# Norm boundaries of a two-block transformer kernel: squares summed by VectorE, the first weight unit in a place of its own, the root taken off later

### What does this kernel compute?

```python
def rmsnorm(x, w):
    xf = x.astype(jnp.float32)
    y = xf * lax.rsqrt(jnp.mean(xf * xf, axis=-1, keepdims=True) + EPS)
    return (y * w.astype(jnp.float32)).astype(x.dtype)
...
    for i in range(DEPTH):          # even: differential attention + SSD; odd: sliding window
        x = x + layer(rmsnorm(x, norm[j]), ...)
    return rmsnorm(x, final_norm)
```

### What does the change do?

The sum of squares: each norm gets eight tiles of its own for the squares; ScalarE writes four during the boundary and four in the stage behind it, and VectorE sums them in three additions of 128x2048, 128x1024 and 128x512 after its first cut of the next stage. GpSimd keeps only the power of the root (and the cuts and multiplications that are no part of a norm). The first weight unit of four boundaries has buffers of its own, and its halves are cut ahead of the boundary. The root is made in a later unit, and banks are read from the fourth step on where `hold=3`. The memory query is no longer divided by its root; the root is a scale of the attention's exponent, and the second query unit is interleaved with the attention. In the feed-forward the root goes into the up half on VectorE, not into the silu on GpSimd. At the end the root comes from a power and two spreads in place of a logarithm and an exponential. 48 small products instead of 18 are made ahead of the first load, and two blocks of the program become one.

```diff
         last_read = {}
+        own_place = {}
+
+        def cut_to(u):
+            return own_place.get(u) or (cut_hi[:, u % CUT, :], cut_lo[:, u % CUT, :])
 
         def cut_high(act, u):
 
             act.wait_ge(raw_loaded[u % RAW], 16 * (u // RAW + 1))
             if u in last_read:
                 act.wait_ge(*last_read[u])
-            elif u - CUT >= first_unit[0]:
+            elif u not in own_place and u - CUT >= first_unit[0]:
                 act.wait_ge(weights_used, u - CUT + 1)
-            act.activation(cut_hi[:, u % CUT, :], raw[:, u % RAW, :], ACT.Copy).then_inc(hi_ready, 1)
+            act.activation(cut_to(u)[0], raw[:, u % RAW, :], ACT.Copy).then_inc(hi_ready, 1)
 
...
         class Setup(Part):
-            WARM = 18
+            WARM = 48
...
             def high(self, act):
                 k = self.did_high
                 self.did_high += 1
                 act.wait_ge(*self.ready(k))
-                act.activation(self.to[0][:, k, :], xf[:, k, :], ACT.Copy, scale=col(self.gain, k)).then_inc(self.out_hi, 1)
-                if k >= 2:
-                    act.wait_ge(self.summed, max(k - 2, 1))
-                act.activation(self.square_at(k), xf[:, k, :], ACT.Square, scale=D ** -0.5).then_inc(self.squared, 1)
+                act.activation(self.to[0][:, k, :], xf[:, k, :], ACT.Copy, scale=self.gain_col(k)).then_inc(self.out_hi, 1)
+
+            def square(self, act):
+                k = self.did_square
+                self.did_square += 1
+                act.activation(self.squares[:, k, :], xf[:, k, :], ACT.Square, scale=D ** -0.5).then_inc(self.squared, 1)
 
...
+            def first_high(self, act):
+                cut_high(act, self.first)
+
+            def first_low(self, dve):
+                cut_low(dve, self.first)
+
...
+                    self.first_low(dve)
                 while self.did_low < KD:
                     self.low(dve)
 
-            def add_square(self, pool, k):
-                pool.wait_ge(self.squared, k + 1)
-                if k > 1:
-                    pool.wait_ge(self.summed, k - 1)
-                pool.tensor_tensor(total_row, self.square_at(0) if k == 1 else total_row, self.square_at(k), ALU.add)\
-                    .then_inc(self.summed, 1)
-
-            def root(self, pool):
+            def add_tiles(self, dve, tiles, to, summed):
+
+                dve.tensor_tensor(tiles[:, 0:4, :], tiles[:, 0:4, :], tiles[:, 4:8, :], ALU.add).then_inc(summed, 1)
+                dve.wait_ge(summed, 1)
+                dve.tensor_tensor(tiles[:, 0:2, :], tiles[:, 0:2, :], tiles[:, 2:4, :], ALU.add).then_inc(summed, 1)
+                dve.wait_ge(summed, 2)
+                dve.tensor_tensor(to, tiles[:, 0, :], tiles[:, 1, :], ALU.add).then_inc(summed, 1)
+
+            def add_squares(self, dve):
+                dve.wait_ge(self.squared, KD)
+                self.add_tiles(dve, self.squares, total_row, self.summed)
+
+            def add_eps(self, dve):
+                a = self.at_s
+                dve.wait_ge(self.totalled, 1)
+                dve.tensor_scalar(ms[:, a:a + NT], ps[:, self.sum_bank, 0:NT], self.eps, None, ALU.add).then_inc(self.mean, 1)
+
+            def pool(self, pool):
                 pool.wait_ge(self.mean, 1)
                 a = self.at_s
                 pool.tensor_tensor(rs[:, a:a + NT], ms[:, a:a + NT], neg_half[:, 0:NT], ALU.pow).then_inc(self.rooted, 1)
 
...
-                    self.late_low(pool)
-
-            def late_low(self, pool):
-                for k in range(KD):
-                    pool.wait_ge(self.late_hi, k + 1)
-                    pool.tensor_tensor(h_lo[:, k, :], self.later(k), h_hi[:, k, :].bitcast(F32), ALU.subtract)\
-                        .then_inc(self.late_lo, 1)
-
...
             def beside_pe(self, pe, unit, k):
                 if (unit, k) == self.total_after:
-                    pe.wait_ge(self.summed, KD - 1)
-                    self.total(pe, total_row, 0)
+                    pe.wait_ge(self.summed, 3)
+                    self.total(pe, self.sum_bank, total_row, 0)
                 if (unit, k) == self.row_after:
                     pe.wait_ge(self.rooted, 1)
                     self.spread(pe, self.row_bank, self.at_s)
 
+            def rest_of_squares(self, act):
+                while self.did_square < KD:
+                    self.square(act)
+
+            def copy_row(self, act):
+                act.wait_ge(self.rowed, 1)
+                act.activation(root_row, ps[:, self.row_bank, :], ACT.Copy).then_inc(self.row_out, 1)
+
+            def high_late(self, act, k):
+                act.wait_ge(self.scaled, k + 1)
+                act.activation(h_hi[:, k, :], self.later(k), ACT.Copy).then_inc(self.late_hi, 1)
+
+            def scale_late(self, dve, k):
+                dve.wait_ge(self.row_out, 1)
+                dve.scalar_tensor_tensor(self.later(k), xf[:, k, :], self.gain_col(k), root_row,
+                                         ALU.mult, ALU.mult).then_inc(self.scaled, 1)
+
+            def low_late(self, dve, k):
+                dve.wait_ge(self.late_hi, k + 1)
+                dve.tensor_tensor(h_lo[:, k, :], self.later(k), h_hi[:, k, :].bitcast(F32), ALU.subtract)\
+                   .then_inc(self.late_lo, 1)
+
             def beside_act(self, act, f):
-                if f == 1:
-                    act.wait_ge(self.rowed, 1)
-                    act.activation(root_row, ps[:, self.row_bank, :], ACT.Copy).then_inc(self.row_out, 1)
-                if self.later and f in (2, 3):
-                    for k in range(4 * f - 8, 4 * f - 4):
-                        act.wait_ge(self.scaled, k + 1)
-                        act.activation(h_hi[:, k, :], self.later(k), ACT.Copy).then_inc(self.late_hi, 1)
+                if f == 0:
+                    self.rest_of_squares(act)
+                if f == 2:
+                    self.copy_row(act)
+                if self.later and 3 <= f < 7:
+                    for k in (2 * f - 6, 2 * f - 5):
+                        self.high_late(act, k)
 
             def beside_dve(self, dve, f):
                 if f == 0:
-                    dve.wait_ge(self.totalled, 1)
-                    a = self.at_s
-                    dve.tensor_scalar(ms[:, a:a + NT], ps[:, self.sum_bank, 0:NT], self.eps, None, ALU.add)\
-                       .then_inc(self.mean, 1)
-                if self.later and f in (2, 3):
-                    for k in range(4 * f - 8, 4 * f - 4):
...
+                if f == 1:
+                    self.add_eps(dve)
+                if self.later and 4 <= f < 8:
+                    for k in (2 * f - 8, 2 * f - 7):
+                        self.low_late(dve, k)
+                if self.later and 3 <= f < 7:
+                    for k in (2 * f - 6, 2 * f - 5):
+                        self.scale_late(dve, k)
...
+            def due(self, i):
+
+                return max(self.last_unit[i] + 1, self.hold)
...
-            def root(self, pool):
+            def pool(self, pool):
                 for i, a in enumerate((self.at_s, self.at_x)):
                     pool.wait_ge(self.mean, i + 1)
...
             def beside_act(self, act, f):
-                if f == 3:
+                if f == 0:
+                    self.rest_of_squares(act)
+                if f == 1:
+                    for k in range(KD):
+                        act.activation(self.later(k), xf[:, k, :], ACT.Square, scale=w_first_root[:, k:k + 1])\
+                           .then_inc(self.squared_w, 1)
+                if f == 4:
                     act.wait_ge(self.rowed, 2)
                     act.activation(root_row, ps[:, self.row_bank, :], ACT.Copy).then_inc(self.row_out, 1)
                     act.activation(root_x_row, ps[:, self.sum_bank, :], ACT.Copy).then_inc(self.row_out, 1)
...
-        norm_q = Norm("norm_q", EPS_B, "norm_mem_q", halves("fourth", ARENA + 16384, ARENA + 20480, KD), out_m.ready,
-                      START["mem_q"], after=out_m)
-        norm_q.row_after = (1, 3)
-        fill_q = Projection("mem_q", "mem_q", [("F",)] * 2, [("dve", "scaled", mem_q[:, j, :], 0.125) for j in range(2)],
-                            norm=norm_q, early=2)
-        run(turn_o, up, out_m, norm_q, fill_q)
...
+        class QueryNorm(Norm):
+
+
+            def beside_pe(self, pe, unit, k):
+                pass
+
+            def beside_act(self, act, f):
+                if f == 0:
+                    self.rest_of_squares(act)
+
+            def beside_dve(self, dve, f):
+                if f == 0:
+                    self.add_squares(dve)
+
...
+        first_q = Projection("mem_q", "mem_q", [("F",)], [("act", "copy", mem_q[:, 0, :], 0.125)], norm=norm_q, early=1)
+        fill_q = Projection("mem_q2", "mem_q2", [("F",)], [("dve", "copy", mem_q[:, 1, :], 0.125)], banks=(6,))
+        fill_q.right = norm_q.to
 
...
+            def root(self, i):
```

(131 more changed lines are left out.)

316 lines of the change are left out of this document (156 added, 160 removed).

### What did one profiled run look like?

The page is one execution under the profiler, slowest core; times in us unless marked ns, Lnnn a source line. Parts: engine busy times, 40 slices in busy tenths (PEclk is TensorE's granted clock), DMA queues, the critical chain, the costliest instruction groups (busy, mean ns, idle before and its releaser), DMA issues. The chain is left out here.

```text
span 1629.2 us, 21176 instructions
## 1 busy us (share of the span) xinstructions
PE 1546.8 (95%) x7930; PEld 1275.1 (78%) x7930; DVE 874.2 (54%) x1641; ACT 691.3 (42%) x1423; POOL 391.6 (24%) x231
## 2 busy tenths in 40 slices
PE   8999999999999999988999999899987999999997
PEld 6788878888787888876888777778866788888886
DVE  5322289857734677635754477847565443434223
ACT  4323356566423376533435545543253332323124
POOL 3201044255303022211212232313254111111002
PEclk9999999999999999998999999999999999999998
DMA  5226256311322421022441111313211323232321
GB/s 196 91 96 176 95 149 158 91 53 47 108 91 91 139 75 40 30 89 77 136 126 54 64 66 53 104 40 104 91 52 40 103 91 103 91 103 91 102 92 65
DMA packets 49860, 149.18 MB, mean 92 GB/s; under 512 B 6560, under 2 KB 8992, under 8 KB 49632
## 3 DMA queue, kind: packets, MB, share of 16 engines
q1 hardware_dynamic: 43840, 136.34, 26.0%
q10 hardware_dynamic: 5920, 11.51, 2.4%
HBM read 126.98 MB, written 2.10 MB: 79 GB/s over the span
## 5 line engine op out<-in xcount | busy, mean ns | idle before, releaser
L230 ACT ACTIVATE cut_hi<-raw 128x1024 fp32r<-128x1024 f32 x228 | 241.5, 1059 | 633.9 <-PE ps L247 628.6
L235 DVE TENSOR_TENSOR cut_lo<-raw,cut_hi 128x1024 fp32r<-128x1024 f32 x168 | 213.6, 1272 | 372.4 <-ACT cut_hi L230 370.6
L247 PE MATMUL ps<-h_hi,cut_hi 128*128 128x512 f32 (+1 forms) x952 | 379.9, 399 | 17.0 <-POOL cut_lo L235 7.6
L249 PE MATMUL ps<-h_hi,cut_lo 128*128 128x512 f32 (+1 forms) x952 | 371.8, 391 | 0.0
L248 PE MATMUL ps<-h_lo,cut_hi 128*128 128x512 f32 (+1 forms) x952 | 371.6, 390 | 0.0
L235 POOL TENSOR_TENSOR cut_lo<-raw,cut_hi 128x1024 fp32r<-128x1024 f32 x60 | 145.9, 2432 | 419.8 <-ACT cut_hi L230 419.8
L247 PEld LDWEIGHTS ps<-h_hi,cut_hi 128*128 128x128 f32 x952 | 180.2, 189 | 65.4 <-issue 12.8
L249 PEld LDWEIGHTS ps<-h_hi,cut_lo 128*128 128x128 f32 x952 | 180.0, 189 | 38.3
L248 PEld LDWEIGHTS ps<-h_lo,cut_hi 128*128 128x128 f32 x952 | 180.3, 189 | 33.3
L3464 POOL TENSOR_TENSOR scr<-scr,big_row 128x512 f32<-128x512 f32 x22 | 39.2, 1782 | 194.7 <-ACT scr L3430 194.7
L1124 PEld LDWEIGHTS ps<-arena,scr 128*128 128x128 f32 x464 | 62.7, 192 | 17.4 <-issue 10.4
(11 more groups left out here) (424 smaller groups left out, 2926.4 us busy)
## 6 DMA issues: line engine op xcount, KB each, us to landing
raw<-weights SPq DMA_DIRECT2D x228, 512.0 KB, 3.2
tiles_r<-tiles_r SPq DMA_DIRECT2D x96, 128.0 KB, 2.3
scr<-scr ACTq DMA_DIRECT2D x34, 64.0 KB, 3.4
xf<-x_in SPq DMA_DIRECT2D x8, 256.0 KB, 7.0
xf<-x_in ACTq DMA_DIRECT2D x1, 2048.0 KB, 8.5
q_stack<-qT_lo ACTq DMA_DIRECT2D x16, 128.0 KB, 2.3
out<-xf SPq DMA_DIRECT2D x8, 256.0 KB, 2.4
consts<-tables ACTq DMA_DIRECT2D x1, 1732.0 KB, 7.0
```

The costliest lines, as they stand in the source:

```text
L230: act.activation(cut_hi[:, u % CUT, :], raw[:, u % RAW, :], ACT.Copy).then_inc(hi_ready, 1)
L235: eng.tensor_tensor(cut_lo[:, u % CUT, :], raw[:, u % RAW, :], cut_hi[:, u % CUT, :].bitcast(F32), ALU.subtract).then_inc(lo_ready, 1)
L247: a = pe.matmul(out, left[0], right[0], start=start, stop=False, **skip)
L249: return a, pe.matmul(out, left[1], right[0], start=False, stop=stop, **skip)
```

### How fast was the old version?

| what | value |
|---|---|
| time, median of 3 | 1628.97 us (1628.5 to 1631.4) |
| the profiled execution's own time, and its span | 1632.14 us, 1629.2 us |
| PE, DVE, ACT, POOL busy | 1546.8, 874.2, 691.3, 391.6 us |
| first norm: first product at, last product of its first unit ends at | 11.70, 23.73 us |
| boundary of the mix, 740 to 752 us | PE busy 5.54 of 12 us, granted clock 0.72 |
| boundary of the memory query, 1190 to 1200 us | PE busy 6.57 of 10 us, granted clock 0.83 |
| memory attention, 1210 to 1230 us | PE busy 15.41 of 20 us |
| boundary of the feed-forward, 1240 to 1250 us | PE busy 2.57 of 10 us, granted clock 0.77 |
| feed-forward, 1270 to 1290 us | PE busy 20.00, DVE 8.86, ACT 6.32, POOL 3.60 of 20 us |
| end, 1620 to 1629 us | PE busy 0 of 9 us |

### What was expected?

TensorE was taken to bound the kernel (busy 1546.8 of 1629.2 us), so only waits and slow-clock stretches could be won. Terms were stated as 32 us together, less a few for VectorE's lists: 1600 us, range 1592 to 1611.

### What happened to the run time?

Faster: a run takes 2.8% less time than it did.

The changed kernel takes 1585.09 us (median of 4 runs, 1578.12 to 1586.08) against 1629.22 us (median of 4 runs); the ratio, which is taken from all of these runs and not from the two medians, is 0.9718, with a 95% interval of 0.9689 to 0.9747. That is faster by 44 us by the medians and by 46 us by the ratio, and the time is 7 us outside the range that was forecast (1592 to 1611). The profiled execution took 1586.08 us with a span of 1584.2 us.

What follows compares the result with a forecast made beforehand.

Steps and rivals of the forecast that it cites:

- The boundary of the mix: At the mix: the 6.89 us wait goes, with about 1.8 us of nine matmuls at the lower clock behind it: 8.5 us.
- The first norm: At the first norm: low halves twice as fast, more warm products keeping the clock, 3.5 us; GpSimd's late halves, 3 us.
- The boundary of the feed-forward: Entering the feed-forward: the 7.43 us wait and slow matmuls behind it shrink to VectorE's own pace: 8 us.
- The memory query: At the memory query: 3.7 us of cut wait, second query unit moved into attention: 6 us, less 1 for an added multiplication.
- The odd block's boundary: At the odd block: a gain of 1.5 us, given without further detail.
- The end: At the kernel's end: logarithm, exponential and their table loads go, so the last six products start 1.5 us earlier.
- VectorE's longer lists: On VectorE, no place named: its longer lists should give back a few us of the summed gain.
- The rival: Feed-forward: TensorE waits 1.8 us in each of 22 pairs, 40 us back, ending at 1637 us; held unlikely, slower 0.05.

### Why was the prediction right or wrong?

The direction was right and the size was not: 29 us were forecast, 44 us came, outside the range. The terms of the sum add up to 31 us and not to the 32 stated, which is a slip of 1 us and explains none of the miss. **The main cause of the measured gain is the work that the norms had put into the lists of GpSimd, VectorE and ScalarE between one stage's last product and the next stage's first two weight units.** Put back together, the squares' sums on GpSimd, the first unit's place and the weighed squares of the mix gave back 31.5 of the 44.1 us (1618.75 us against 1631.33 before). The largest part is GpSimd's sums of the squares: with them put back (and with them four squares of ScalarE in each boundary) the kernel took 1601.79 us, 14.6 us of the gain gone. The first unit's place and early cut are worth 6.2 us by the whole time (1593.39 us without them) and 10.8 us between the same products, the difference being three low-clock stretches elsewhere in the kernel that came in one run and not in the other. With both put back the kernel took 1607.81 us, and the mix's list of weighed squares on top of them makes the remaining 10.9.

- *The boundary of the mix, forecast at 8.5 us: 15.7 came, 13.9 of it won and 1.8 only moved to a later unit. This is the step that failed.* The prediction took the 6.89 us wait there for the first unit's cut, which an early cut would end. The timeline before shows two waits, and that one, at 746.46 us, is the second unit's:

```profile
732.24 0.50 PE L247 MATMUL ps<-third_hi,cut_hi 128*128 128x512 f32 x1 [4.13 <-POOL cut_lo L235]
...
736.05 1.78 DVE L2243 TENSOR_TENSOR arena<-scr 128x512 f32<-128x512 f32 x1
...
737.94 5.74 DVE L2243 TENSOR_TENSOR arena<-arena,scr 128x512 f32<-128x512 f32 x4
...
743.78 1.49 DVE L2243 TENSOR_TENSOR arena<-arena 128x512 f32<-128x512 f32 x2
745.19 1.22 DVE L235 TENSOR_TENSOR cut_lo<-raw,cut_hi 128x1024 fp32r<-128x1024 f32 x1
```

  The first unit had waited 4.13 us at 732.24, which was left out of the sum, although the total of 17.9 us for such waits contained it; the 4.3 us that went there are most of the 5.4 us by which the term was too small. The second unit's cut stood behind seven additions of VectorE, four of which took 1.44 us each beside GpSimd. With only these additions put back, the second unit waited 5.71 us again, with its first unit in a place of its own. After the change neither unit waits:

```profile
709.50 0.39 PE L252 MATMUL ps<-third_hi,norm_m_whi 128*128 128x512 f32 x1
...
713.87 1.22 DVE L241 TENSOR_TENSOR cut_lo<-raw,cut_hi 128x1024 fp32r<-128x1024 f32 x1 [0.19 <-ACT cut_hi L235]
...
715.15 0.50 PE L252 MATMUL ps<-third_hi,cut_hi 128*128 128x512 f32 x1
```

- *The odd block's attention, a term that the sum leaves out without a reason: 5.9 us between the same products.* This is the second step that failed. The change also moves the gate's bias from a second operation of VectorE to ScalarE. The prediction read the norms only. The page before listed 5.9 us of waits for `o_tok`, 4.4 of them there; with only the bias put back these 4.4 us were back and the stretch was 5.6 us longer than one at the same clock. The total time of that run (1588.06 us) doesn't confirm it, as the clock moved by as much.

- *The first norm, forecast at 6.5 us: 9.2 came.* The mechanism was right: VectorE's low halves fell from 1.61 to 0.69 us and the clock stayed high. The warm products ended at 13.72 us, 0.9 us earlier than estimated, and the end of the wait for the late halves (the divided tiles' low halves, which had been GpSimd's) gave 4.4 us (products 32 to 40) in place of 3. The change does two things there: VectorE makes these halves, and four more units (products 32 to 64) read the undivided tiles, so that the halves are first needed at product 64. Which of the two ended the wait was not tested. With GpSimd's sums put back, the low halves took 1.65 us each, one per addition of 1.67 us. The Trainium skill, "SBUF — State Buffer", section "SBUF: two separate sides", says that VectorE's operations with two SBUF inputs and GpSimd's that read SBUF share a pair of ports, which whoever starts first holds for its whole instruction. This case agrees that the two take turns: 0.69 us alone, 1.65 us and one for one beside GpSimd. It does not show whole durations added up, as 0.69 and 1.27 us (GpSimd's shortest such addition before the change) would make 1.96 us.

- *The boundary of the feed-forward, forecast at 8 us: 10.1 came.* The wait of 7.43 us is gone, with 0.12 us from the start of the old stage's last product to that of the new stage's first, and the 6.8 us of slow clock behind it went too. The mechanism was right and the term 2 us too small.

- *The memory query, forecast at 5 us: 3.9 came, all of it ahead of the first product.* The second query unit was to fill the idle time of the attention. From the first query product to the end of the memory's output product TensorE took 47.3 us before and 47.3 us after. The first exponential came 3.6 us earlier (13.84 us after the first query product, not 17.46), but from it to that end 33.5 us passed in place of 29.9: each step now has a multiplication of 0.23 us behind its maximum and some have products of the second unit in front, and TensorE still waits 3.1 us for GpSimd's weighing. That reading is of the two traces; no run separates the parts.

- *The odd block's boundary, forecast at 1.5 us: 4.9 us in its stretch*, of which the clock is up to 1.7 us (6.8 us of low clock before, 3.4 after). With the first unit's place and GpSimd's sums both put back the first product there waited 1.3 us again and the first three units took 4.2 us more (1.6 of it at the lower clock), so the term was too small. *The end, forecast at 1.5 us: 1.5.*

- *VectorE's longer lists were to give back a few us: they did, in the mix's projections, 4.8 of the 6.6 us lost there.* The other 1.8 are the small products of the root, which stand later. One new wait of 1.6 us for VectorE is there, and a low-clock stretch of 6.8 us behind it costs about 3.2 (products 800 to 900 took 72.6 us with the first unit's place and GpSimd's sums put back, where there is no such stretch, and 75.8 here).

- *The rival, 1.8 us of waiting in each of the feed-forward's 22 pairs,* did not appear: its 519 products after the first units took 344.0 us both before and after.

The rest of the gain, 12.6 us with the three parts put back, is by the traces mostly the bias and the late halves (5.6 and 4.4 us); it was not taken apart further. The range was missed chiefly by two things: the mix (5.4 us too small) and the odd block's attention (5.9 us left out).

### What carries over to other kernels?

Between two stages, write down for each engine what stands in its list ahead of the next two operand tiles that TensorE needs, not only the first, and move everything else behind them: here about 25 us of 1629 (14.6 for the squares' sums, 10.9 for the weighed ones) lay in sums that nobody needed for another unit. A sum on GpSimd is not free because GpSimd is idle: beside VectorE operations that read two SBUF tiles it set their pace (1.65 us each in place of 0.69). And a total of waits in the profile (17.9 us in 7 waits) should be split into its single waits before a sum is made; a change's small edits that are not in its title want a row each as well.

### What did the runs show of the hardware?

The lower clock came not only behind the long waits of the boundaries. The changed kernel's trace has stretches of 3.4 us at 1.2 GHz that begin at 349.3, 571.1 and 663.3 us, the first at the end of the even block, the second in the odd block's attention and the third at that attention's end, and in the 20 us ahead of each TensorE was busy for 18.5 to 18.7 us. Each came behind an idle time of 1.3 to 1.5 us. The kernel's four runs took 1578.12 us at a mean granted clock of 0.996 and 1584.99 to 1586.08 at 0.989 to 0.991: up to 0.5% of the time came and went together with the clock. A difference of under 5 us between two such kernels is better read between the same products of two traces than from medians.
